# Eleven unread TensorE products in the routing of a two-block kernel

## What was changed

A function `unread(n)` is added, which makes `n` products of the identity (128x128) with 512 columns of `h2` into bank 7, and it is called in five places, with 2, 1, 3, 1 and 4 products. Nothing reads their results, and they wait for nothing.

```diff
@@ -1920,6 +1920,10 @@
                 pe.wait_ge(lgs_sb, YORD.index(t) + 1)
                 return nc.tensor.matmul(PS[:, 6, NE * t:NE * (t + 1)], lgs[:, t, :], C["fold"], start=True, stop=True)
 
+            def unread(n):
+                for _ in range(n):
+                    nc.tensor.matmul(PS[:, 7, :], C["ident"], h2[:, 3, 0:512], start=True, stop=True)
+
             mixed(2)
             mixed(3)
             mixed(1)
@@ -1933,11 +1937,16 @@
             folded(2)
             folded(3)
             turned(1)
+            unread(2)
             logits(1)
+            unread(1)
             folded(1)
             turned(0)
+            unread(3)
             logits(0)
+            unread(1)
             folded(0).then_inc(lg_ps, 1)
+            unread(4)
             pe.wait_ge(aff_done, 1)
             for t in range(TT):
                 last = nc.tensor.transpose(PS[0:NE, 5, t * P:(t + 1) * P], aff[:, t, :], C["ident"])
```

## The computation

```python
x = x + gt1 * y
h2 = modulate(rms_norm(x, norm_ffn[li]), sh2, sc2)
x = x + gt2 * expert_choice_ffn(h2, w_router[li], w_gate[li], w_up[li], w_down[li])

def expert_choice_ffn(h, w_router, w_gate, w_up, w_down):
    B, T, D = h.shape
    cap = CAPACITY_FACTOR * T // N_EXPERTS                     # 64
    aff = jax.nn.softmax((h @ w_router).astype(jnp.float32), axis=-1)
    gval, idx = lax.top_k(jnp.swapaxes(aff, 1, 2), cap)
    xe = jax.vmap(lambda hb, ib: hb[ib])(h, idx)
    hid = jax.nn.silu(jnp.einsum('becd,edf->becf', xe, w_gate)) * jnp.einsum('becd,edf->becf', xe, w_up)
    ye = jnp.einsum('becf,efd->becd', hid, w_down) * gval[..., None].astype(h.dtype)
    ...
```

## Where the time went without the edit

| | |
|---|---|
| median of 3 runs | 3077.88 us (3076.82 to 3078.61) |
| the profiled execution | 3083.64 us, span 3081.8 us |
| granted TensorE clock, mean | 0.989 |
| busy: PE, DVE, ACT, POOL | 97%, 54%, 39%, 31% |
| DMA rate in slices 10 to 14 of 40 (693 to 1079 us) | 427, 428, 428, 429, 429 GB/s |

### One profiled run, no edit

One profiled execution on the slowest core, in us unless ns is written; L12 is line 12 of the kernel. 1 busy time (PEld: TensorE's weight loads), 2 busy tenths in 40 slices (PEclk: granted clock), 3 DMA queues, 4 the chain that ended last, 5 costly groups with the idle time before them and its releaser, 6 DMA issues.

```text
span 3081.8 us, 58018 instructions
## 1 busy us (share of the span) xinstructions
PE 2981.5 (97%) x24182; PEld 2523.5 (82%) x24182; DVE 1659.4 (54%) x2706; ACT 1192.7 (39%) x2273; POOL 965.4 (31%) x685
## 2 busy tenths in 40 slices
PE   7999899999999989999999999999999999999998
PEld 5678788544444449999998999999999999889996
DVE  4257755532212246848384558456676455477583
ACT  3155423110000035535524546346454443364453
POOL 1030367100000024233564432344332366343322
PEclk9999999989999999999999999999999999999999
DMA  7531100359999962322221122222232222113321
GB/s 306 223 128 55 70 3 3 139 212 427 428 428 429 429 267 75 110 83 103 80 100 56 56 97 100 93 103 76 109 110 76 97 83 83 56 69 110 110 79 52
DMA packets 38227, 440.07 MB, mean 143 GB/s; under 512 B 6104, under 2 KB 6744, under 8 KB 11994
## 3 DMA queue, kind: packets, MB, share of 16 engines
q1 hardware_dynamic: 36536, 435.29, 36.0%
q10 hardware_dynamic: 1448, 1.31, 0.1%
HBM read 433.69 MB, written 2.11 MB: 141 GB/s over the span
## 4 chain that ended last, share of the span: by engine, by line
PE 58%; DVE 2%; ACT 2%; issue 1%; POOL 0%; DVEq 0%; ACTq 0%
PE PS L3068 23%; PE PS L2936 23%; PE PS L2933 4%; PE PS L2947 2%; PE PS L3469 2%; PE PS L2524 1%; PE PS L3504 1%; PE PS L2530 1%; PE PS L3487 1%; ACT w_hi L2865 1%; DVE t_lo L3039 0%; ACT h_hi L2746 0%; PE PS L2537 0%; ACT low L2749 0%; PE PS L3464 0%
## 5 line engine op out<-in xcount | busy, mean ns | idle before, releaser
L2878 POOL TENSOR_TENSOR w_lo<-low,w_hi 128x512 fp32r<-128x512 f32 (+4 forms) x310 | 630.9, 2040 | 1520.1 <-ACT w_hi L2865 1515.2
L2865 ACT ACTIVATE w_hi<-low 128x512 fp32r<-128x512 f32 (+3 forms) x670 | 486.2, 745 | 474.9 <-PE PS L2936 290.0
L3068 PE MATMUL PS<-t_hi,w_hi 128*128 128x264 f32 (+1 forms) x1152 | 327.1, 284 | 7.8 <-ACT low L3142 7.8
L3068 PE MATMUL PS<-t_hi,w_lo 128*128 128x264 f32 (+1 forms) x1152 | 327.6, 284 | 0.0
L3068 PE MATMUL PS<-t_lo,w_hi 128*128 128x264 f32 (+1 forms) x1152 | 326.3, 283 | 0.0
L2883 DVE TENSOR_TENSOR w_lo<-low,w_hi 128x512 fp32r<-128x512 f32 x360 | 258.9, 736 | 32.0 <-ACT w_hi L2865 30.9
L3068 PE MATMUL PS<-h_hi,w_lo 128*128 128x264 f32 (+1 forms) x864 | 244.9, 283 | 0.0
L3068 PE MATMUL PS<-h_hi,w_hi 128*128 128x264 f32 (+1 forms) x864 | 244.5, 283 | 0.4 <-issue 0.4
L3068 PE MATMUL PS<-h_lo,w_hi 128*128 128x264 f32 (+1 forms) x864 | 244.8, 283 | 0.0
L2936 PE MATMUL PS<-g_hi,w_hi 128*128 128x264 f32 x1056 | 230.9, 286 | 1.2 <-DVE high L3330 1.2
L2936 PE MATMUL PS<-g_lo,w_hi 128*128 128x264 f32 x1056 | 228.6, 284 | 0.0
(11 more groups left out here) (474 smaller groups left out, 6696.4 us busy)
## 6 DMA issues: line engine op xcount, KB each, us to landing
arena<-wts_dram SPq DMA_DIRECT2D x101, 2048.0 KB, 18.9
low<-wts_dram SPq DMA_DIRECT2D x77, 2048.0 KB, 7.7
arena<-wmod_dram SPq DMA_DIRECT2D x9, 2048.0 KB, 8.9
low<-wts_dram SPq DMA_DIRECT2D x12, 1536.0 KB, 6.5
arena<-na_bias_dram SPq DMA_DIRECT2D x16, 512.0 KB, 3.6
high<-tab_dram SPq DMA_DIRECT2D x1, 2225.0 KB, 25.3
arena<-x_cols_dram SPq DMA_DIRECT2D x1, 2048.0 KB, 8.4
arena<-x_dram SPq DMA_DIRECT2D x1, 2048.0 KB, 8.0
```

The source lines that it names most:

```text
L2865: nc.scalar.activation(hi, raw, ACT.Copy).then_inc(w_h.sem, 1)
L2878: nc.gpsimd.tensor_tensor(lo, raw, hi.bitcast(F32), ALU.subtract).then_inc(w_lp.sem, 1)
L3068: last = nc.tensor.matmul(PS[:, b, 0:n], wt[wi][:, k, :], xs[xi], start=(i in (0, 1, 3) and k == 0 and j == 0), stop=(k == 3 and j == 2), ...
```

## Forecast, written ahead of the run

One routing chain bounds it, and the experts pass its delay on whole: affinities' transposes 3.0 us late, less 0.4 us for their shorter run, move the rounds 2.7 us; the gather may lose up to 0.6 us; 3080.9 us, range 3078.5 to 3084.0.

## On the chip

New time over old: 1.0013, so close to no change.

| | before | with the eleven products |
|---|---|---|
| median | 3078.96 us (3074.49 to 3083.32, 21 runs) | 3083.37 us (3078.76 to 3087.69, 21 runs) |
| ratio | | 1.0013, 95% interval 1.0008 to 1.0019 |
| the profiled execution's span | 3081.8 us | 3079.0 us |
| granted clock, mean | 0.989 | 0.992 |

The kernel is slower by 0.13%, about 4 us. The two profiled executions have it the other way round: the one with the products is 2.8 us shorter. The first stretch to differ lies 200 us and more ahead of the change. In the windows view (stretch, length, busy PE, PEld, DVE, ACT and POOL with their records, clock, DMA share and rate) the kernel before has this line

The account below looks back on a forecast made before the run.

Parts of the forecast that it names:

- The waits against the work: TensorE in the routing: products outlast three waits, so the affinities' transposes start 3.0 us late and VectorE's rounds move 2.7 us.
- the last four products: Before the affinities' transposes: 3.43 us of work in a 1.77 us wait, ending only at 634.9.
- The clock comes back: Routing's small steps: with no gap the full clock stays; a tile's transposes take 1.07 us, not 1.97 us.
- The way to 3086 us: Routing chain: clock falls all the same, products take up to 1.7 us each, 8 us lost; chance of over 0.2% slower 0.11.
- The wait that opens behind: Before the last transposes: fifteen older products still take 12.9 us, and the wait grows from 0.71 us to about 3 us.
- up to 0.6 us of low clock: At the gather: what the longer wait before the last transposes may cost it.
- The delay passes to the end whole: Experts' stage: weights stream at 427 to 429 GB/s from their first free slot, so the first expert's delay reaches the end.
- The term that was mis-sized: Routing: the clock the products give back, against 0.70 over 622 to 626 us and tile transposes of 1.97 us.
- the 3.0 us of the prediction: Affinities' transposes: start 3.0 us later than 631.81, because the four products end only at 634.9.
- The forecast of a change within 0.2%: Whole kernel: time stays within 0.2% of the kernel before, chance 0.86.
- the forecast of 3080.9 us: Whole kernel's predicted time with the eleven products, range 3078.5 to 3084.0 us.

Follow-up runs that it names:

- second pair of profiles: Both kernels, without and with the eleven products, profiled once more unchanged, one run of each: 3082.68 us without, 3087.28 us with them.

## Review

### Why the prediction was right, and what it took for fixed

**The main cause.** The unread products last longer than the waits they were put into, and what runs over stands in the single chain of the routing: with them the kernel took 3083.37 us against 3078.96 us, and the copy of the turned affinities, which starts the search for the top 64, came 2.47 to 3.74 us later. Eleven products take 11 x 0.857 = 9.4 us. In a profile of each kernel, counted from the start of tile 1's transposes, the softmax began 1.3 us later, that copy 2.5 us later (14.16 against 11.69 us), the first gate and up product 3.05 us later and the last combining products of the experts 2.8 us later; in a second pair of profiles the last number was 6.1 us. Their mean, 4.5 us, lies in the interval of the measured ratio (2.5 to 5.9 us on 3079 us), but two pairs are too few to make a size of it. With three times as many products the kernel took 3105.05 us against 3080.24 us, a ratio of 1.0080 (1.0061 to 1.0099): that the length of the products reaches the end is shown. With the same eleven products cut to 128 columns, which end inside the waits, the copy started at 10.00 us; the time, 3081.67 us, ratio 1.0006 (0.9996 to 1.0015), is too wide to tell this kernel from either of the other two.

**The second part of the delay.** Not all of it is overrun. In the second pair 2.47 of the 6.2 us arise behind the search for the top 64: from the ranks' transposes to the first gate and up product the kernel before took 9.50 us at the full clock and the one with the products 11.97 us, with the low clock in it. In the first pair both kernels had a low clock there, and the difference was 0.57 us. That the products cause it is not shown: every kernel with added products had a low clock in that stretch (10.91 to 12.45 us in six profiles), and the kernel without them in one of its two profiles (11.13 and 9.50 us).

**The waits against the work.** The prediction set 1.72, 2.57 and 3.43 us of products against waits of 1.14, 0.69 and 1.77 us and had the affinities' transposes 3.0 us late, and their copy 2.7 us. Measured in the first pair of profiles: 2.89 us and 2.47 us. That the last four products cost by what they run over the softmax was right as well: without them the copy started 1.65 us earlier.

**The clock comes back.** Expected and right: the granted clock was 1.00 over 616 to 643 us with the products, and tile 0's transposes took 1.07 us instead of 1.97 us. The Trainium skill ("TensorE: Matmul & The Clock Gate", section "What's actually happening") says that activity releases the throttle and that there are two states, 1.2 and 2.4 GHz; the traces here agree, with 1.00 and 0.50 in the windows that hold no change. Much less work went with it too: with eleven products of 128 columns the clock was 1.00 through the same steps, as in all six profiles with added products. But in a second profile of the kernel before, these steps ran at 1.00 without any, up to the wait for the softmax. The way to 3086 us that the prediction named, a clock that falls all the same, was not seen in the routing's small steps.

**The wait that opens behind.** The fifteen older products, which fill TensorE's wait while VectorE searches, were to end in 12.9 us and leave a wait of about 3 us behind them. They took 13.04 us, and the wait was 3.00 us instead of 0.71 us. The reason is the clock and not the later start: the prediction says that they "still" take 12.9 us, but in the kernel before they took 15.35 us, from a low clock, and 14.19 us in its second profile (wait 1.90 us), while the rounds took 15.83 or 15.84 us from the copy to the ranks' transposes in all eight profiles. With the products of 128 columns the rounds started 4.16 us earlier than with the wide ones, and the wait was 2.99 us all the same. The "up to 0.6 us of low clock" for it was 0.57 us in the first pair of profiles (0.46 us in the ranks' transposes and the copy behind them, 0.11 us in the gather). As a rule it isn't shown: in three other kernels with the same wait of 2.99 us the ranks' transposes took 0.65 or 0.66 us, as after a short wait. In two of them (the products cut to 128 columns, and the last four left out) the gather paid instead (10.00 and 10.33 us to its last record, against 9.12 us); with three times the products it took 8.79 us. With eleven products and eighteen older products in place of fifteen the wait was 0.42 us and the first gate and up product came at 41.12 us instead of 41.70 us, a difference within that scatter.

**The delay passes to the end whole.** Right. From the first gate and up product to the last combining products it took 452.7 to 453.1 us in all eight profiles, and from there to the end 1968.8 to 1970.5 us. Against the first profile without products, a delay of 21.1 us at the start of the experts, with three times the products, was one of 21.0 us at their end. The weights stream at 427 to 429 GB/s through that stage, and the first refill goes out when the first slot's products are done, 45.40 us instead of 42.35 us after tile 1's transposes.

**The term that was mis-sized.** The prediction took the kernel before from one execution, in which the clock had fallen right after the first wait. It credited the products with what they save against that low clock. In a second execution of the same kernel the clock stayed at 1.00 through nearly the same waits (1.14 and 0.74 us), the copy of the affinities began at 10.42 us instead of 11.69 us, and the gather ran at the full clock, 7.38 us instead of 9.01 us. Against that execution the products give back only the shorter transposes of the affinities (0.60 us instead of 1.02 us), and the delay is 3.7 us at the copy and 6.2 us at the first gate and up product. So the 3.0 us of the prediction was the low end of a delay that differs between executions, 2.8 and 6.1 us in the two pairs. The forecast of a change within 0.2% held, with 3083.37 us near the upper end of its range. Of the 2.5 us by which it lies above the forecast of 3080.9 us, 1.1 us come from the base: the forecast started from 3077.88 us, the median of three runs, and the median of 21 is 3078.96 us.

**What stays open.** The two pairs are no measure of how often the clock falls early in the kernel without products; why the low clock falls into the gather in one execution and not in another is not known; how the delay splits between overrun and clock on the average of many executions was not measured.

### What to carry to other kernels

Work that keeps TensorE busy is free only while it is shorter than the wait it fills; take the length of each wait from the timeline and fit the filler to it by its columns, since the clock was up with narrow products as well. When a filler keeps the clock up, look at the next filler down the line: it runs faster, so it fills less of its wait (13.04 us instead of 15.35 us, and the wait behind it grew from 0.71 to 3.00 us). And before crediting a change with a clock that it restores, look at a second execution of the kernel before: the low clock in a stretch can be an accident of that execution.

### What the runs showed of the hardware that was not expected

- The same instructions ran at different clocks in different executions. In one the clock was 0.70 over the four microseconds with a wait of 1.14 us in them and 0.50 over the next eight; in another it stayed at 1.00 through nearly the same waits and fell only after 630 us, for under 4 us.
- The same gather (64 records in the trace), from its start to the first gate and up product, took from 7.31 to 10.26 us over the eight profiles, by where the low clock fell in it; an idle time of 3 us in front of it did not settle which (8.72 us with three times the products, 10.26 us with seven, both with 2.99 us).
- The stages ahead of the routing scatter more than the whole effect: tile 1's transposes started between 615.5 and 621.7 us in eight profiles, early in the two where the clock over 300 to 400 us was 0.97 and later in those with 0.91 to 0.93.
